# Fourteen convolution taps in plain fp32 on four 64x64 tiles of TensorE, with means and norm rearranged

### Which function is being tuned?

```python
def conv_module(xn, buf, w1, b1, w_dw, b_dw, ln_g, ln_b, w2, b2):
    u = xn @ w1 + b1
    u = u[..., :D_MODEL] * jax.nn.sigmoid(u[..., D_MODEL:])
    full = jnp.concatenate([buf.astype(u.dtype), u], axis=1)
    y = lax.conv_general_dilated(full, w_dw.astype(full.dtype)[:, None, :], window_strides=(1,),
                                 padding='VALID', dimension_numbers=('NWC', 'WIO', 'NWC'),
                                 feature_group_count=D_MODEL) + b_dw      # 31 taps, each channel by itself
    y = jax.nn.silu(layer_norm(y, ln_g, ln_b))
    return y @ w2 + b2, full[:, -(CONV_W - 1):]

# gated linear attention, per head and block, and the merge with attention
    attn = jnp.einsum('bihd,bjhd,bijhd->bhij', q, k, decay)
    o = jnp.einsum('bhij,bjhv->bihv', attn, v) + jnp.einsum('bihd,bhdv->bihv', q * jnp.exp(b), S)
    ob = rms_norm(ob.astype(gb.dtype), onorm_g) * jax.nn.silu(gb)
    cat = jnp.concatenate([oa.reshape(B, T, WA), ob.reshape(B, T, VB).astype(oa.dtype)], axis=-1)
    return cat @ w_out
```

### What was edited?

The first 14 taps go to TensorE instead of 11, without a split into parts. A diagonal is 64 columns wide and serves both halves of a channel block. Two taps are made together on four 64x64 tiles: tap t on the two straight tiles, from `glu`, and tap t+7 on the two crossed tiles, from `glu_swap`, a copy in which the two halves of the channels are exchanged (GpSimd issues its two transfers per block). The sums of lower and upper rows are kept in two pairs of banks, so VectorE adds two of them. The means are added behind the last gated product, in banks 0 and 1. Centring, squares, variance, deviation, reciprocal, scaling and SiLU go by halves of 288 frames, and the first unit of the second pointwise product as well. The loop over blocks 1 and 2 of TensorE is unrolled. In layer 0 the load of the Sqrt table, the split of the projection's first weights and the spread of the head norms are issued earlier, and ten products without use are added before the pairs of the last frame block.

```diff
-PE_TAPS = 11
+PE_TAPS = 14
+PAIRS = PE_TAPS // 2
...
+            glu_swap = sb(mix, "glu_swap", [P, 2, FW])
+            diag = sb(mix, "diag", [P, 2, PE_TAPS, P // 2])
+            fold = sb(mix, "fold", [P, P // 2])
...
+    CH = CW // 2
+    def cv_half(c):
+        return slice(c * CH, (c + 1) * CH)
+    def cv_frames(c):
+        if c == 0:
+            return ((slice(0, CH), slice(0, CH)),)
+        return ((slice(CH, SEQ), slice(CH, SEQ)), (slice(SEQ, TOK), slice(SEQ + PAD, SEQ + PAD + DEC)))
+    def cv_span(c):
+        return slice(0, CH) if c == 0 else slice(CH, TOK)
+    def cv_sq_of(j):
+        return sq[:, j // 2 % 2, cv_half(j % 2)]
...
+        pool.tensor_tensor(fold[:], ident[:, 0:P // 2], ident[:, P // 2:P], ALU.add).then_inc(glu_edges, 1)
+        for m in range(KT):
+            pool.wait_ge(slot_free[1], m + (tile0(U_PW1) // 2 + 1))
+            pool.wait_ge(taps_done, m + 1)
+            for b in range(2):
+                to, of = slice(b * (P // 2), (b + 1) * (P // 2)), slice((1 - b) * (P // 2), (2 - b) * (P // 2))
+                pool.dma_start(glu_swap[to, m % 2, :], glu[of, m, :]).then_inc(swapped[m % 2], 16)
...
     # ScalarE, gated linear attention
+            if m == 6:
+                act.activation(no_use[:], eps[:], ACT.Sqrt)
+            if m == 16:
+                act.wait_ge(pairs_done, 20)
+                split_hi(U_OUT, 0, 0)
...
-        act.activation(no_use[:], eps[:], ACT.Sqrt)
-        act.wait_ge(pairs_done, 20)
-        split_hi(U_OUT, 0, 0)
...
     # ScalarE, convolution
-            act.activation(glu_h[:, s, :], glu[:, bass.ds(m, 1), :].rearrange("p o t -> p (o t)"), ACT.Copy)\
-                .then_inc(glu_hi, 1)
...
             for t in range(PE_TAPS):
-                for part, w in ((diag_h, w_dw_h[:].bitcast(F32)), (diag_l, w_dw_l[:])):
-                    w = w.rearrange("p k c -> p (k c)")
-                    ins = act.activation(part[:, s, t, :], ident[:], ACT.Identity,
-                                         scale=w[:, bass.ds(m * PE_TAPS + t, 1)])
+                w, at = (w_dw, m * CONV + t) if t < PAIRS else (dw_swap, m * PAIRS + (t - PAIRS))
+                ins = act.activation(diag[:, s, t, :], fold[:], ACT.Identity,
+                                     scale=w[:].rearrange("p k c -> p (k c)")[:, bass.ds(at, 1)])
...
+        act.activation(no_use[:], eps[:], ACT.Sqrt)
+        def cv_deviation(c):
+            act.wait_ge(cv_var, KT * (c + 1))
+            act.activation(rstd[:, cv_half(c)], sum_ps(1, CH)[:, c, :], ACT.Sqrt, bias=eps[:, 0:1]).then_inc(cv_std, 1)
+        for j in range(2 * KT):
+            c, k = j // KT, j % KT
+            act.wait_ge(cv_centred, j + 1)
+            if j >= 4:
+                act.wait_ge(cv_var, j - 3)
+            act.activation(cv_sq_of(j), cv[:, k, cv_half(c)], ACT.Square).then_inc(cv_sq, 1)
+            if j == KT + 2:
+                cv_deviation(0)
+        cv_deviation(1)
+        for j in range(2 * KT):
+            c, k = j // KT, j % KT
+            act.wait_ge(cv_norm, j + 1)
+            if j >= 3 and c == 0:
+                act.wait_ge(cv_lo, j - 2)
+            src = cv[:, k, cv_half(0)] if c == 0 else xn[:, j % 3, cv_span(1)]
+            act.activation(xn[:, j % 3, cv_span(c)], src, ACT.Silu, ...)
+            act.activation(x_h[:, k, cv_span(c)], xn[:, j % 3, cv_span(c)], ACT.Copy).then_inc(cv_hi, 1)
...
     # TensorE
+        def by_halves(u0, s, xh, xl, ready):
...
+            for t in range(2):
+                for k in range(KT):
+                    ready(t, k)
+                    for m in range(2):
+                        w = slice(m * P, (m + 1) * P)
+                        for q, (a, b) in enumerate(((w_h, xh), (w_h, xl), (w_l, xh))):
+                            ins = pe.matmul(ps[:, 2 * m + t, 0:HALF], a[s][:, k, w], b[:, k, t * HALF:(t + 1) * HALF],
+                                            start=(k == 0 and q == 0), stop=(k == KT - 1 and q == 2))
...
+                if d and c == TT:
+                    pe.wait_ge(ob_ready, 2 * d - 2)
+                    keep_clock(10, 4)
...
         def concat(k):
-            if k == 4:
+            if k == 3:
                 pe.wait_ge(ob_rstd, 1)
...
             pe.wait_ge(diag_ready, m + 1)
-            pe.wait_ge(glu_lo, m + 1)
+            pe.wait_ge(slot_free[1], m + (tile0(U_PW1) // 2 + 1))
+            pe.wait_ge(swapped[s], (i + d // 2) * 32 + 32)
             pe.wait_ge(conv_ready, m + 1)
-            for t in range(PE_TAPS):
-                for q, (a, b) in enumerate(((diag_h, glu_h), (diag_h, glu_l), (diag_l, glu_h))):
-                    for c in range(2):
-                        at = t + c * (CW // 2)
-                        ins = pe.matmul(sum_ps(1, CW // 2)[:, c, :], a[:, s, t, :], b[:, s, at:at + CW // 2],
-                                        start=(t == 0 and q == 0), stop=(t == PE_TAPS - 1 and q == 2))
+            x = glu[:, m, :]
+            for t in range(PAIRS):
+                for c in range(2):
+                    for across in range(2):
+                        for r in range(2):
+                            rows, to = (slice(h * (P // 2), (h + 1) * (P // 2)) for h in (r, 1 - r if across else r))
+                            tap = t + PAIRS * across
+                            at = tap + c * CH
+                            src = glu_swap[rows, s, at:at + CH] if across else x[rows, at:at + CH]
+                            ins = pe.matmul(sum_ps(r, CH)[to, c, :], diag[rows, s, tap, :], src,
+                                            start=(t == 0), stop=(t == PAIRS - 1))
             ins.then_inc(taps_done, 1)
...
         gated(KT // 2 - 1, 1)
         add_taps(KT // 2 - 1, 0)
-        add_mean(KT // 2 - 1, -1)
...
+        pe.wait_ge(slot_free[0], tile0(U_PW2) // 2)
+        for k in range(KT - 2):
+            add_mean(k)
         add_taps(KT // 2 - 1, 1)
-        add_mean(KT // 2 - 1, 0)
-        add_mean(KT // 2 - 1, 1, stop=True).then_inc(cvmean, 1)
+        add_mean(KT - 2)
+        pe.wait_ge(slot_free[1], tile0(U_PW2) // 2)
+        add_mean(KT - 1)
-        for k in range(KT):
-            keep_clock(8 if k == 0 else 2, 0)
-            pe.wait_ge(cv_sq, k + 1)
-            mean_of(sum_ps(1, CW // 2), sq[:, k % 2, :], mean_d, CW // 2, k == 0, k == KT - 1).then_inc(cv_var, 1)
-        keep_clock(70, 0)
-        project(U_PW2, 4, x_h, x_l, X_PW2)
+        for j in range(2 * KT):
+            c, k = j // KT, j % KT
+            if j == 0:
+                keep_clock(8, 2)
+            pe.wait_ge(cv_sq, j + 1)
+            pe.matmul(sum_ps(1, CH)[:, c, :], mean_d[:], cv_sq_of(j), start=(k == 0), stop=(k == KT - 1))\
+                .then_inc(cv_var, 1)
+        keep_clock(30, 2)
+        by_halves(U_PW2, 0, x_h, x_l, lambda t, k: pe.wait_ge(cv_lo, t * KT + k + 1))
+        unit(U_PW2, 0, 1, x_h, x_l)
...
     # VectorE
+        split_lo(U_OUT, 0, 0)
         new_state(18)
         new_state(19)
         gated_ob(2)
         gated_ob(3)
-        split_lo(U_OUT, 0, 0)
...
             dve.wait_ge(taps_done, m + 3)
-            yh = y.rearrange("p (a t) -> p a t", a=2)
-            dve.tensor_tensor(yh, sum_ps(1, CW // 2), yh, ALU.add).then_inc(conv_step, 1)
+            for n, sums in enumerate((y, odd)):
+                sums = sums.rearrange("p (a t) -> p a t", a=2)
+                dve.tensor_tensor(sums, sum_ps(n, CH), sums, ALU.add).then_inc(conv_step, 1)
             dve.tensor_tensor(y, y, odd, ALU.add).then_inc(conv_ready, 1)
...
+        for c in range(2):
+            dve.wait_ge(cvmean, c + 1)
+            for k in range(KT):
+                y = cv[:, k, cv_half(c)]
+                dve.scalar_tensor_tensor(out=y, in0=ps[:, c, 0:CH], scalar=-1.0, in1=y, op0=ALU.mult,
+                                         op1=ALU.add).then_inc(cv_centred, 1)
...
+        cv_inverse(0)
+        for j in range(2):
+            cv_scaled(j)
+        cv_inverse(1)
+        for j in range(2 * KT):
+            dve.wait_ge(cv_hi, j + 1)
+            l, src, h = (a[:, n, cv_span(j // KT)] for a, n in ((x_l, j % KT), (xn, j % 3), (x_h, j % KT)))
+            dve.tensor_tensor(l, src, h.bitcast(F32), ALU.subtract).then_inc(cv_lo, 1)
+            if j + 2 < 2 * KT:
+                if j + 2 >= KT:
+                    dve.wait_ge(cv_lo, j)
+                cv_scaled(j + 2)
```

More of the change, by code:

```diff
@@ L54 @@
 FFN_ORDER = [("up", 0)] + [s for c in range(1, NF) for s in (("up", c), ("down", c - 1))] + [("down", NF - 1)]
-X_MIX0, X_CAT, X_FFN0, X_MIX1, X_PW2, X_FFN1 = (8 * n for n in range(6))
+X_MIX0, X_CAT, X_FFN0, X_MIX1, X_FFN1 = (8 * n for n in range(5))
 V_MIX, V_FFN, V_B1, V_BDW, V_LNG, V_LNB, V_B2, V_GB, V_ON, V_QG, V_KG = 0, 16, 32, 48, 56, 64, 72, 80, 82, 83, 84
@@ L117, in hybrid_kernel @@
     w_dw = sb(ctx, "w_dw", [P, KT, CONV])
-    w_dw_h = sb(ctx, "w_dw_h", [P, KT, PE_TAPS], F32R)
-    w_dw_l = sb(ctx, "w_dw_l", [P, KT, PE_TAPS])
+    dw_swap = sb(ctx, "dw_swap", [P, KT, PAIRS])
```

(115 more changed lines are left out.)

22 lines of the change are left out of this document (2 added, 20 removed).

### What did one profiled run look like?

The page is one execution under the profiler, slowest core; times in us unless marked ns, Lnnn a source line. Parts: engine busy times, 40 slices in busy tenths (PEclk is TensorE's granted clock), DMA queues, the critical chain, the costliest instruction groups (busy, mean ns, idle before and its releaser), DMA issues.

```text
span 1408.7 us, 26166 instructions
## 1 busy us (share of the span) xinstructions
PE 1363.2 (97%) x10848; PEld 1313.6 (93%) x10848; DVE 738.2 (52%) x1026; ACT 493.4 (35%) x797; POOL 71.4 (5%) x99
## 2 busy tenths in 40 slices
PE   6999999889999999999999999988999999999998
PEld 5999788779999999999998999967999999999998
DVE  6684568565544334343335998986454434334322
ACT  4321556434333123132123553626343313223111
POOL 5100100002000000000010000000200000000000
PEclk9999999999999999999999999999999999999999
DMA  5422400312332222223221101101232222232221
GB/s 168 154 85 83 142 26 1 124 39 90 90 90 90 90 90 88 91 76 104 85 67 58 61 31 60 60 3 36 90 90 90 90 90 90 90 90 87 93 73 52
DMA packets 104654, 112.99 MB, mean 80 GB/s; under 512 B 3343, under 2 KB 102266, under 8 KB 104315
## 3 DMA queue, kind: packets, MB, share of 16 engines
q1 hardware_dynamic: 102459, 101.43, 22.8%
q0 software_dynamic: 2048, 10.36, 2.2%
q10 hardware_dynamic: 64, 0.02, 0.0%
HBM read 104.58 MB, written 7.21 MB: 79 GB/s over the span
## 4 chain that ended last, share of the span: by engine, by line
PE 87%; DVE 7%; ACT 4%; issue 1%; DMA 1%; POOL 0%; SPq 0%; ACTq 0%; DVEq 0%; POOLq 0%
PE ps L942 69%; PE ps L1285 4%; PE ps L1059 4%; PE ps L927 2%; DVE rstd L1472 1%; PE ps L1076 1%; PE ps L965 1%; PE ps L1109 1%; PE ps L1093 1%; PE ps L1166 1%; DVE w_l L1378 1%; ACT w_h L546 1%; PE ps L923 1%; ACT xn L864 1%; DMA x_rows<-in_x_prompt 1%
## 5 line engine op out<-in xcount | busy, mean ns | idle before, releaser
L942 PE MATMUL ps<-x_h,w_h 128*128 128x272 f32 x1248 | 263.1, 292 | 10.0 <-DVE x_l L1407 7.2
L1378 DVE TENSOR_TENSOR w_l<-w_raw,w_h 128x2048 fp32r<-128x2048 f32 x92 | 211.8, 2302 | 108.2 <-ACT w_h L546 108.2
L546 ACT ACTIVATE w_h<-w_raw 128x2048 fp32r<-128x2048 f32 x92 | 175.4, 1906 | 236.1 <-PE ps L942 236.1
L942 PE MATMUL ps<-x_h,w_l 128*128 128x272 f32 x1248 | 257.8, 289 | 0.0
L942 PE MATMUL ps<-x_l,w_h 128*128 128x272 f32 x1248 | 257.7, 288 | 0.0
L942 PE MATMUL ps<-xf_h,w_h 128*128 128x272 f32 x1024 | 211.6, 288 | 0.0
L942 PE MATMUL ps<-xf_h,w_l 128*128 128x272 f32 x1024 | 210.5, 288 | 0.0
L942 PE MATMUL ps<-xf_l,w_h 128*128 128x272 f32 x1024 | 210.3, 287 | 0.0
L942 PEld LDWEIGHTS ps<-x_h,w_h 128*128 128x128 f32 x1248 | 196.1, 189 | 15.2 <-DVE x_l L1407 9.4
L942 PEld LDWEIGHTS ps<-x_l,w_h 128*128 128x128 f32 x1248 | 196.6, 189 | 0.0
L942 PEld LDWEIGHTS ps<-x_h,w_l 128*128 128x128 f32 x1248 | 195.7, 190 | 0.0
(11 more groups left out here) (249 smaller groups left out, 1672.3 us busy)
## 6 DMA issues: line engine op xcount, KB each, us to landing
w_raw<-in_w_ffn_up SPq DMA_DIRECT2D x32, 1024.0 KB, 5.6
w_raw<-in_w_ffn_down SPq DMA_DIRECT2D x32, 1024.0 KB, 5.1
w_raw<-in_w_in_ab SPq DMA_DIRECT2D x12, 1024.0 KB, 5.2
w_raw<-in_c_w_pw SPq DMA_DIRECT2D x12, 1024.0 KB, 5.4
w_raw<-in_w_out_ab SPq DMA_DIRECT2D x4, 1024.0 KB, 5.2
resid_scratch<-resid POOLq DMA_DIRECT2D x1, 2176.0 KB, 7.7
resid<-resid_scratch POOLq DMA_DIRECT2D x1, 2176.0 KB, 8.8
x_rows<-in_x_prompt SPq DMA_DIRECT2D x4, 512.0 KB, 5.8
```

The costliest lines, as they stand in the source:

```text
L546: act.activation(w_h[s][:], w_raw[:, s], ACT.Copy).then_inc(w_hi, 1)
L942: ins = pe.matmul(ps[:, 2 * m + t, 0:HALF], a[s][:, k, w], b[:, k, t * HALF:(t + 1) * HALF], start=(k == 0 and q == 0), stop=(k == KT - 1 ...
L1378: dve.tensor_tensor(w_l[s][:], w_raw[:, s], w_h[s][:].bitcast(F32), ALU.subtract).then_inc(w_lo, 1)
```

### How fast was the old version?

| what | us |
|---|---|
| median of 3 runs (range) | 1410.98 (1409.44 to 1411.54) |
| profiled execution: time / span | 1410.41 / 1408.7 |
| TensorE busy (share of the span) | 1363.2 (97%) |
| VectorE busy | 738.2 (52%) |
| ScalarE busy | 493.4 (35%) |
| chain that ended last: TensorE, VectorE, ScalarE | 87%, 7%, 4% |
| granted TensorE clock, mean | 0.995 of full speed |
| one accumulating tap of VectorE (L1796), mean duration / spacing in the chain | 0.817 / 0.73 |
| TensorE waits before VectorE's addition of its sums (L1801) in the stage: VectorE idle | 9.8 |
| chain at the end of gated linear attention: table load for Sqrt (L746), at 299.58 | 1.28 |
| then high part of the projection's first weights (L546), at 301.08 | 1.81 |
| then their low part (L1378), at 302.92 | 2.29 |
| then the low part of its input (L1407), at 305.21, and the product from 305.99 | 0.65 |

### What was expected?

TensorE was taken to bound the convolution stage, VectorE following closely. 1411 - 18 (loop) - 9 (norm) - 4.5 (gated attention) = 1379.5 us, plus 1 us for waits: 1380.5 us, range 1372 to 1395.

### Faster or slower?

Run time went down by 1.2%.

The changed kernel takes 1394.23 us (median of 4 runs, 1393.04 to 1395.58) against 1410.84 us before (4 runs on the same chip, 1409.44 to 1411.54): a ratio of 0.9884, with a 95% interval of 0.9867 to 0.9901. It is 16.6 us faster. The forecast was 1380.5 us, in a range of 1372 to 1395.

The account below looks back on a forecast made before the run.

Parts of the forecast that it names:

- The taps: TensorE's convolution taps: 14 groups of four overlapping 64x64 products at 0.51 us each, 7.2 us per block instead of 8.81.
- The loop: Convolution block loop: a block falls from 21.7 to 19.15 us with the mean out; seven blocks save 18 us.
- The products that the change does not touch: TensorE products outside the changed stages: the forecast sum has no term for them.
- Gated linear attention: Gated-attention tail: the weight split (1.81 and 2.29 us) and a table load leave the path, saving 4.5 us.
- Behind the last block: After the last convolution block: six delayed means and the last taps take back what VectorE saves there, net zero.
- The norm by halves: Norm after the convolution: halves overlap and TensorE starts on the first, saving 9 us after a wait for second weights.
- The strongest counter-case: Convolution taps: tiles overlap only in twos, block 11.95 + 13.6 us, loop loses 27 us, total about 1424; slower: chance 0.08.

### Why the forecast of 30 us came out as 16.6 us

The changed kernel is 16.6 us faster (1394.23 against 1410.84 us), mainly because the loop of the convolution is 16.2 us shorter: 14 taps in plain fp32 on four 64x64 tiles take 6.96 us per block where 11 taps in three fp32r products took 8.81, and the product for the mean (0.97 us) left the loop. With the four products of a group kept to two tiles, the taps took 13.73 us and the kernel 1445.19 us, so the overlap of all four is what pays. What the norm (5.0 us) and gated linear attention (2.6 us) gained beside it was lost again: 5.1 us in the products ahead of and behind the convolution, 2.0 us behind its last block, and 0.2 us ahead of all. The forecast of 1380.5 us had this mechanism, and missed 13.7 us, mostly in the other terms.

- **The taps: right.** Foretold 7.2 us, measured 6.96. The forecast took the overlap from two products of 64 rows each in the attention scores of the kernel before, which shows it for two; that four overlap too was inferred, and it held. The page "TensorEngine Tiling (Array Packing)" of the Trainium skill, in "Key Properties", says that different tiles can load weights and multiply in parallel; the trace agrees, with four records that start within about 0.02 us of each other.
- **The loop: 16.2 us, not 18.** The forecast took the mean out of seven blocks, but only five were in that stretch (1.9 us too much). It also kept the gated product at 11.95 us; it takes 12.2 now, which costs 1.6 us over six of them. The taps gave 1.6 us more than foretold. Of the longer gated product 0.07 us is the address effect below. The other 0.2 us lies at the switch from tiles to the full array: there the first pair of products starts 0.33 us behind the last group and the second pair 0.36 us behind the first. In the kernel before, where the first block's taps were followed by a gated product without a mean between, the same two distances were 0.27 and 0.25 us. The same page says in the same section that a change of the tiling mode drains TensorE; the trace agrees, with about 0.2 us at this switch, though no run tells a drain from another cost of it.
- **The products that the change does not touch: foretold as unchanged, 6.1 us slower in all.** This is the largest miss. By the profiles 5.1 us of it lie ahead of and behind the convolution module, 0.4 us in the loop and 0.5 us in the second pointwise product. The change freed 480 bytes per partition ahead of the tiles that TensorE streams (x_h, its split input, and those behind it), and so moved x_h from 96 to 0 modulo 128. The same 2976 products of the first feed-forward part went from 370.38 to 372.84 us. With 480 bytes left unused in their place the products took 370.38 us and the kernel 1388.11; with x_h and all behind it put at 96 modulo 128 it was 370.36 us; and the kernel before, moved to 0, had 372.84 us. So the addresses are the cause, shown both ways. Why they matter is not known.
- **Gated linear attention: foretold 4.5 us, measured 2.6.** Without the products without use that the change adds, the stage took 59.35 us against 64.28 before, so the term came to 4.9 us, but in part by luck. The forecast took it from the split of the weights and the table load, 5.4 us of the chain. TensorE had other products to do meanwhile and stood for only 2.9 us of this, and 0.2 us of it is left. Another 1.7 us came from the clock: behind that pause it was 0.83 between 306 and 316 us, and the products of the projection's first unit took 13.04 us; without the pause it was 1.00 and they took 11.32. The last 0.5 us lies between these and the next unit. The forecast also did not price the four groups of ten products without use. They stand between a ready operand and the pairs, and cost 2.3 us.
- **Behind the last block: foretold 0, measured +2.0 us.** Six means and the last taps, which only start when the cache rows are transposed and copied, take longer than VectorE's taps: VectorE had finished at about 920.4 us and idled 4.6 us until 925.0. The means took 7.02 us instead of 5.8 (six times the 0.97 us of the loop), since the granted clock was 0.84 to 0.90 between 905 and 918 us, behind 3.4 us in which TensorE stood: part of that time at 1.2 instead of 2.4 GHz. No run tried another order here.
- **The norm by halves: foretold 9 us, measured 5.0.** The first unit of the product now ends at about 956.4 us, but TensorE then stood until 960.03 us for the split of the next weights, which ScalarE and VectorE only begin when their last SiLU is made, and then ran at a granted clock of 0.83 for a while. The forecast had the wait and not the clock. With the split made earlier, this stage was 4.3 us shorter and the kernel took 1388.17 us, so without the pause the stage is 9.3 us shorter than before. The SiLU of the first half also starts only behind the second deviation and a table load of 1.28 us, so the first half overlaps with less than it could; no run tried it earlier. The page "ScalarE: Activation LUTs" of the Trainium skill, in "What ACT_TABLE_LOAD costs", gives about 1283 ns for the load and about 1380 ns for a drain; the trace has the load, 1.28 us, and no such drain, as ScalarE's instructions next to it stand 0.02 us away on either side.

The strongest counter-case, tiles that overlap only in twos, was priced at 1424 us. With only two tiles in use it measured 1445.19 us: the 13.6 us for the taps was right (13.73). The loop got 31.2 us longer instead of 27, for the same reasons as above, the stretch behind the last block got 7.5 us longer where the forecast had nothing, and the norm gave 4.0 us instead of 9.

### What carries over to other kernels?

Plain fp32 on four 64x64 tiles beats three fp32r products for diagonal weights, 0.50 against 0.80 us for a tap of all 128 channels and 576 columns, when every group names four different tiles; with two it is 0.98 us, the slowest of the three. Price the switch back to the full array, too. When a small tile's size changes, all tiles behind it move: look at the time per product in a part that the change does not touch, before its gain is put down to the change. A stage that is made faster must have its next weights ready, or the pause costs twice, as it did twice here: once as a wait, and once as a lower clock behind it.

### What did the runs show of the hardware?

- The rate of TensorE depends on SBUF addresses, most likely on those of what it streams. For 128x272 fp32r products: 124.45 ns each with x_h at 96 modulo 128, 125.3 at 0, 125.6 at 32 and 126.1 at 64 (370.4, 372.8, 373.7 and 375.3 us over 2976). Three traces at 96 and five at 0 repeat this to 0.02 us; 32 and 64 have one trace each. The weights did not move when x_h alone did; whether the distance between the two addresses matters wasn't tried.
- Behind a pause of 3.4 us TensorE's granted clock fell to a mean of 0.83 over 10 us, so some of it at 1.2 instead of 2.4 GHz, and 336 products took 43.88 instead of 42.34 us.
- The same code can lose far more to the clock. In one execution of the kernel before with its later tiles moved, the clock was 0.50 (1.2 GHz) from 280 to 310 us, and the end of gated linear attention took 79.27 instead of 64.28 us. From 270 to 280 us TensorE had been busy for 7.28 us there; in the execution whose clock stayed at 1.00 until 300 us it was 7.29.
- A 64x64 product of 288 columns in plain fp32 on one of four tiles costs 0.12 us in effect (6.96 us over 56 products), where a full-array product of the same length costs 0.485 us.
- From 64x64 tiles back to the full array costs about 0.2 us (0.33 and 0.36 us from group to group, against 0.27 and 0.25 us without the switch).
